# Modulation blocks inside the norms of a diffusion backbone: the eight contraction chunks of a block spread over four 32-column groups of TensorE's array

**Trace summary.** The page is one execution under the profiler, slowest core; times in us unless marked ns, Lnnn a source line. Parts: engine busy times, 40 slices in busy tenths (PEclk is TensorE's granted clock), DMA queues, the critical chain, the costliest instruction groups (busy, mean ns, idle before and its releaser), DMA issues. The chain is left out here.

```text
span 5851.5 us, 89758 instructions
## 1 busy us (share of the span) xinstructions
PE 4634.7 (79%) x32848; PEld 2589.0 (44%) x32848; DVE 3250.2 (56%) x7082; ACT 1582.0 (27%) x4481; POOL 1626.6 (28%) x1404
## 2 busy tenths in 40 slices
PE   7897999994668788787888787697864887888876
PEld 1344888883343343333333332154633333333322
DVE  2325555553466666666666664282334666666664
ACT  0003333330023333332333232112401333323332
POOL 0000000000024444444444455000001444444453
PEclk8999999997879999999999999898777999999999
DMA  7435222229579999999999999632126999999998
GB/s 281 152 86 157 74 78 74 79 55 265 174 294 418 407 418 420 400 419 400 420 392 418 414 408 420 233 93 88 62 104 243 418 419 409 420 397 420 401 420 347
DMA packets 549182, 1696.90 MB, mean 290 GB/s; under 512 B 69346, under 2 KB 345106, under 8 KB 378772
## 3 DMA queue, kind: packets, MB, share of 16 engines
q0 software_dynamic: 184320, 1342.26, 55.7%
q1 hardware_dynamic: 309876, 312.60, 16.4%
q10 hardware_dynamic: 54560, 36.71, 2.0%
HBM read 1587.52 MB, written 103.96 MB: 289 GB/s over the span
## 5 line engine op out<-in xcount | busy, mean ns | idle before, releaser
L2260 PE MATMUL pe_sum<-pe_ring,pe_spread 128*128 128x512 f32 x5120 | 2395.3, 613 | 680.0 <-ACT pe_spread L2320 598.7
L2199 POOL DMA_INDIRECT pe_ring<-in_experts,pe_chosen x1280 | 1570.4, 1227 | 2954.4 <-PE pe_sum L2260 1511.3
L2447 DVE CUSTOM_DVE_ANT_0 pe_junk<-pe_ring,pe_h 128x1024 f32<-128x1024 f32 x1280 | 1567.6, 1225 | 1117.7 <-DMA pe_ring<-in_experts,pe_chosen 1046.9
L2260 PEld LDWEIGHTS pe_sum<-pe_ring,pe_spread 128*128 128x128 f32 x5120 | 942.0, 193 | 2003.9 <-issue 1002.0
L2312 ACT ACTIVATE pe_ge<-pe_dots 128x2 f32<-128x2 f32 x640 | 130.1, 203 | 2166.1 <-DVE pe_dots L2447 2166.0
L2320 ACT ACTIVATE pe_spread<-ident,pe_w 128x128 f32<-128x128 f32 x1280 | 444.0, 394 | 60.0 <-ACT pe_w L2315 2.0
L2231 PEld LDWEIGHTS pe_pq<-pe_hT,pe_wq 128*128 128x128 f32 x2560 | 318.0, 197 | 111.6 <-issue 71.8
L2231 PE MATMUL pe_pq<-pe_hT,pe_wq 128*128 128x128 f32 x2560 | 317.4, 280 | 39.1 <-DMA pe_hT<-scratch_h_feat 39.1
L2315 ACT ACTIVATE pe_w<-pe_prob,pe_ge 128x1 f32<-128x1 f32 x1280 | 307.0, 287 | 22.0 <-ACT pe_ge L2312 1.3
L900 POOL COPY rk_value<-rk_raw 128x256 f32<-128x256 f32 x24 | 10.6, 441 | 980.4 <-DMA rk_vec<-scratch_vecs 542.6
L678 PE MATMUL pj_ps<-pj_w,pj_xm 128*128 128x512 f32 x512 | 219.9, 592 | 0.0
(11 more groups left out here) (300 smaller groups left out, 5075.1 us busy)
## 6 DMA issues: line engine op xcount, KB each, us to landing
norm_mix0jw<-in_ada_w SPq DMA_DIRECT2D x12, 2048.0 KB, 8.7
rk_raw<-scratch_parts SPq DMA_DIRECT2D x48, 512.0 KB, 5.3
scratch_parts<-pj_o SPq DMA_DIRECT2D x42, 512.0 KB, 3.7
pe_ring<-in_experts,pe_chosen POOLq DMA_INDIRECT x1280, 17.5
pe_wq<-in_peer_wq SPq DMA_DIRECT2D x16, 1024.0 KB, 13.6
norm_mix1jw<-in_ada_w SPq DMA_DIRECT2D x8, 2048.0 KB, 9.4
scratch_mb<-rk_mbo SPq DMA_DIRECT2D x48, 256.0 KB, 3.1
gc_w<-in_gla_w_in SPq DMA_DIRECT2D x24, 512.0 KB, 4.4
```

The costliest lines, as they stand in the source:

```text
L2199: pool.indirect_dma_start(ring[j % RING][:, :], None, table, bass.IndirectOffsetOnAxis(ap=chosen[:, j:j + 1], axis=0)).then_inc(gathered[j ...
L2260: last = pe.matmul(sums[half][:, :], spread_w[o % DIAGS][:, :], ring[o % RING][:, D + half * 512:D + half * 512 + 512], start=(o == 0), st ...
L2447: dve.tensor_tensor_reduce(junk[:, :], ring[j % RING][:, 0:D], h[:, :], 1.0, 0.0, ALU.mult, ALU.add, dots[:, j:j + 1]).then_inc(dotted, 1)
```

**Old kernel.**

- median of 3 runs (lowest, highest): 5853.04 us (5849.63, 5855.77)
- the profiled execution, and its span: 5853.3 us, 5851.5 us
- PE, DVE, ACT, POOL busy: 4634.7, 3250.2, 1582.0, 1626.6 us
- matmuls of the jobs, first norm: x192, busy 86.5 us
- matmuls of the jobs, norm of layer 1: x128, busy 61.6 us
- jobs' weight loads, first norm: x12 of 2048.0 KB, median 8.7 us from issue to landing
- jobs' weight loads, norm of layer 1: x8 of 2048.0 KB, median 9.4 us
- HBM over the whole span: 289 GB/s

**Computes.**

```python
D_MODEL = 1024; DEPTH = 2            # 512 latent and 256 context tokens, float32
silu_c, silu_cc = jax.nn.silu(c), jax.nn.silu(c_ctx)
for i in range(DEPTH):
    mod_l = jnp.split((silu_c @ ada_w[i] + ada_b[i])[:, None, :], 6, axis=-1)   # (1,1024) @ (1024,6144)
    mod_c = jnp.split(silu_cc @ ada_w[i] + ada_b[i], 6, axis=-1)
    h_l = rms_norm(x, norm_mix[i]) * (1 + mod_l[1]) + mod_l[0]                  # ada_modulate
    h_c = rms_norm(ctx_s, norm_mix[i]) * (1 + mod_c[1]) + mod_c[0]
    ...
```

**Modification.** Chunk c of a job's contraction goes to output partitions 32 x (c mod 4) of one PSUM bank, at the matching column position of the array, so that chunks c and c + 4 accumulate there. VectorE then copies the bank (128 x 512) to SBUF, a matmul with a 128 x 2 matrix of ones and zeros (`pick`) adds the four partial sums into a second bank, and the bias is added from there. The sum of job m - 1 is issued after the chunks of job m. At the start of the stage VectorE clears both banks and builds `pick` in three additions.

```diff
--- before.py
+++ after.py
@@ -290,7 +290,10 @@
         job_w = [sb(f"{tag}jw{n}", [P, KD, ADA_BLOCK]) for n in range(JOB_BUFS if jobs else 0)]
         job_b = [sb(f"{tag}jb{n}", [2, ADA_BLOCK]) for n in range(len(jobs))]
         job_o = [sb(f"{tag}jo{n}", [2, ADA_BLOCK]) for n in range(len(jobs))]
-        job_ps = [held.enter_context(nc.psum_tensor(f"{tag}jps{n}", [2, ADA_BLOCK], F32)) for n in range(JOB_BUFS if jobs else 0)]
+        job_ps = [held.enter_context(nc.psum_tensor(f"{tag}jps{n}", [P, ADA_BLOCK], F32)) for n in range(2 if jobs else 0)]
+        job_sum = [held.enter_context(nc.psum_tensor(f"{tag}jsum{n}", [2, ADA_BLOCK], F32)) for n in range(2 if jobs else 0)]
+        job_parts = [sb(f"{tag}jp{n}", [P, ADA_BLOCK]) for n in range(2 if jobs else 0)]
+        pick = sb(f"{tag}pick", [P, 2])
         segments = SEGMENTS[1:] if which == 3 and layer == DEPTH - 1 else SEGMENTS
         gain_sb = sb(tag + "g", [P, D])
         factors = [sb(f"{tag}f{seg}", [P, D]) for seg in range(2)]
@@ -298,12 +301,13 @@
         bufs = [(sb(f"{tag}x{a}", [P, D]), sb(f"{tag}sq{a}", [P, D]), sb(f"{tag}st{a}", [P, 4]), sb(f"{tag}h{a}", [P, D]),
                  sb(f"{tag}hT{a}", [P, KD, P]), held.enter_context(nc.psum_tensor(f"{tag}ps{a}", [P, KD, P], F32)))
                 for a in range(2)]
-        with twin_stage(nc, "vectors_loaded", "factored", "ahead_loaded", "jb_loaded", "j_multiplied", "j_added", "j_stored",
+        with twin_stage(nc, "vectors_loaded", "factored", "ahead_loaded", "jb_loaded", "j_multiplied", "j_added", "j_stored", "j_ready", "j_moved", "j_summed",
                         *[f"jw_loaded{n}" for n in range(JOB_BUFS)], "loaded", "squared", "rooted", "norm", "turned", "copied",
                         "h_stored", "stored") as (block, sems):
-            vectors_loaded, factored, ahead_loaded, jb_loaded, j_multiplied, j_added, j_stored = sems[0][:7]
-            jw_loaded = sems[0][7:7 + JOB_BUFS]
-            sems = [s[7 + JOB_BUFS - 3:] for s in sems]
+            (vectors_loaded, factored, ahead_loaded, jb_loaded, j_multiplied, j_added, j_stored, j_ready, j_moved, j_summed
+             ) = sems[0][:10]
+            jw_loaded = sems[0][10:10 + JOB_BUFS]
+            sems = [s[10 + JOB_BUFS - 3:] for s in sems]
             PAIRS_HERE = sum(hi - lo for _, lo, hi in segments) // 2
             jobs_of = [[m for m in range(len(jobs)) if m * PAIRS_HERE // max(len(jobs), 1) == n] for n in range(PAIRS_HERE)]
 
@@ -321,19 +325,53 @@
                         n += 1
 
             def job_tensor(pe, m):
+
+
                 buf = m % JOB_BUFS
                 pe.wait_ge(jw_loaded[buf], 16 * (m // JOB_BUFS + 1))
-                if m >= JOB_BUFS:
-                    pe.wait_ge(j_added, m - JOB_BUFS + 1)
+                if m == 0:
+                    pe.wait_ge(j_ready, 5)
+                if m >= 2:
+                    pe.wait_ge(j_moved, m - 1)
                 for c in range(KD):
-                    last = pe.matmul(job_ps[buf][:, :], act[:, c, :], job_w[buf][:, c, :], start=(c == 0), stop=(c == KD - 1))
+                    at = 32 * (c % 4)
+                    last = pe.matmul(job_ps[m % 2][at:at + 2, :], act[:, c, :], job_w[buf][:, c, :], start=(c < 4),
+                                     stop=(c >= 4), tile_position=(0, at))
                 last.then_inc(j_multiplied, 1)
+                if m:
+                    job_total(pe, m - 1)
+                if m == len(jobs) - 1:
+                    job_total(pe, m)
+
+            def job_total(pe, m):
+                pe.wait_ge(j_moved, m + 1)
+                if m >= 2:
+                    pe.wait_ge(j_added, m - 1)
+                pe.matmul(job_sum[m % 2][:, :], pick[:, :], job_parts[m % 2][:, :], start=True, stop=True).then_inc(j_summed, 1)
+
+            def job_first(dve):
+                for ps in job_ps:
+                    dve.memset(ps[:, :], 0.0).then_inc(j_ready, 1)
+                for q in range(3):
+                    dve.tensor_tensor(pick[:, :], pick[:, :] if q else ident[:, 0:2], ident[:, 32 * q + 32:32 * q + 34], ALU.add
+                                      ).then_inc(j_ready, 1)
+                    dve.wait_ge(j_ready, 3 + q)
 
             def job_vector(dve, m):
                 if m == 0:
                     dve.wait_ge(jb_loaded, 16 * len(jobs))
                 dve.wait_ge(j_multiplied, m + 1)
-                dve.tensor_tensor(job_o[m][:, :], job_ps[m % JOB_BUFS][:, :], job_b[m][:, :], ALU.add).then_inc(j_added, 1)
+                if m >= 2:
+                    dve.wait_ge(j_summed, m - 1)
+                dve.tensor_copy(job_parts[m % 2][:, :], job_ps[m % 2][:, :]).then_inc(j_moved, 1)
+                if m:
+                    job_added(dve, m - 1)
+                if m == len(jobs) - 1:
+                    job_added(dve, m)
+
+            def job_added(dve, m):
+                dve.wait_ge(j_summed, m + 1)
+                dve.tensor_tensor(job_o[m][:, :], job_sum[m % 2][:, :], job_b[m][:, :], ALU.add).then_inc(j_added, 1)
 
             def loads(sp):
 
@@ -449,6 +487,8 @@
 
             @block.vector
             def _(dve):
+                if jobs:
+                    job_first(dve)
                 dve.wait_ge(vectors_loaded, 16 * (1 + 2 * len(segments)))
                 for seg, _, _ in segments:
                     dve.scalar_tensor_tensor(factors[seg][:, :], factors[seg][:, :], 1.0, gain_sb[:, :], ALU.add, ALU.mult
```

**Effect.** The edit saved 0.72% of the run time.

The change took 5810.1 us, median of 4 runs (5801.11 to 5820.56), beside 5851.34 us before (5847.72 to 5855.77): a ratio of 0.9928, 95% interval 0.9915 to 0.9940, or 41 us less. The profiled execution, 5801.11 us with a span of 5799.1 us, is the fastest of the four.

What follows compares the result with a forecast made beforehand. The prediction took TensorE's jobs to bound both norms, with weights then limiting too. Savings of 39 us in the first norm and 32 in the second summed to 71 us, giving 5782 us, 5766 to 5815 in 8 cases of 10.

Steps and rivals of the forecast that it cites:

- TensorE's jobs bound both norms before: Both norms: TensorE sets the pace, a pair's four jobs taking 28.30 us for 64 records, so savings there shorten the kernel.
- The size of the overlap: a factor near two, 3.5 us a job: Norm jobs: records in different column groups run together, about 3.5 us a job instead of 7.1, not a factor of four.
- The added work is mostly hidden: Per job, a sum matmul (0.9 us) and a VectorE copy (0.7 us) are mostly hidden behind the next job.
- the case that column groups don't overlap: Strongest way to slower: no overlap at 512 columns; sums and tails add about 22 us, 5875 us; chance of slower 0.08.
- 39 us from the first norm and 32 us from the other: First norm ends near 131 us, 39 us earlier; second norm takes 49 instead of 78 us, taken as 32 saved.
- some 3 us for the fourth weight block: First norm: some 3 us of waiting, beside three stretches of 14 us, two gaps of 8 and 2 for the last sum.
- 5 us of waits: Second norm: 5 us of waits beside 28 us of jobs and 16 of gaps, 49 us in all.
- 3 us were taken on top of the 29 us: Second norm: 32 us saved was taken, as a better overlap still helps there, though its terms gave 49 instead of 78.
- The weight queue limits too: 63 us for twelve blocks, all done near 129 us: First norm: twelve 2.1 MB blocks at 401 GB/s take 63 us; with 6 MB of tokens and results the queue ends near 129.
- Short stretches at the lower clock cost a few us: Norm jobs: short stretches after waits may run at the lower clock (0.50), costing a few us.

**Why the prediction was right, and where it was off.**

**The main cause.** The kernel is 41 us faster because matmuls in different column groups of the array run at the same time. With all chunks of a job in one group and everything else of the change kept, the kernel took 5876.9 us beside 5855.9 before, 21 us slower, and a job came every 7.73 us; with four groups it comes every 2.58 us and the kernel took 5810.1 beside 5851.3. Both norms together shrank by 43.5 us in the profiled executions, close to the 41 us of the medians.

**TensorE's jobs bound both norms before.** Right. Before, a pair's 64 matmul records stood back to back in 28.30 us, and the next pair's work waited for them.

**The size of the overlap: a factor near two, 3.5 us a job, since the two records of a chunk share a group.** The overlap is there; the factor was mis-sized. Four groups are full in every step of 0.43 us: 16 records in 4 steps, 1.7 us, and 2 more steps for the sum. With the chunks spread over two groups a job with its sum took 4.30 us, which is 3.4 us and the sum's 0.9, the very job that the prediction counted on, and the kernel had then a ratio of 0.9921 against 0.9919 with four in the same comparison. So the wrong factor did not matter for the time: either way a job is shorter than the 5.2 us in which its weights come (2.1 MB at 401 GB/s). That four groups also left the longest store waiting longer, 41.5 us against 31.3, may have taken back part of their lead.

**The added work is mostly hidden.** Half right. VectorE's copy is hidden. The sum matmul is not, on TensorE: it takes two of six steps. With no overlap the added work cost 21 us, near the 22 us that the prediction gave for the case that column groups don't overlap.

**39 us from the first norm and 32 us from the other.** This is the step that failed: 26 and 17 us came (107.4 to 81.2 us, 83.7 to 66.4 us). The sum for the first norm had one wait, some 3 us for the fourth weight block, and the one for the other norm had 5 us of waits (and 3 us were taken on top of the 29 us that it gave). The term that both lacked is the store of the transposed tiles. Faster jobs release weight loads sooner (from 71.6 us instead of 74.9 us), so the loads overlap the store, and the store's small packets take turns with large ones (504 against 504 packets from 76 to 94 us, 7.47 against 0.26 MB). It landed after up to 41.1 us instead of at most 9.7, and the second pair's copies, the chunk sums behind them and the next weight loads waited: TensorE stood still for 13.4 us in the first norm and for 14.8 us in the other. In the first norm the rest of the sum nearly came out: the first four jobs took 17.0 us with their wait (14 and 3 counted), and the gaps between the pairs' jobs 8 us each. For the four jobs that is partly luck, since shorter jobs and a longer wait (4.7 us) cancelled. With three buffers for that tile, so that nobody waits for the store, the kernel was 61 us faster than before (ratio 0.9891, interval 0.9874 to 0.9907), and the norms were shorter by 34.2 us (107.4 to 73.2) and 23.6 us (83.7 to 60.1). The same buffers in the kernel before brought nothing (ratio 1.0001), so the wait is made by the change. Weight loads in 2 KB packets brought the longest store down to 18.8 us, which shows the cause of the delay; the kernel took 5807.9 us, no less than the change, as the weights then came later (waits of 6.9, 5.6 and 5.0 us for them in the first norm). That each DMA engine takes turns between the queues packet by packet is also what the Trainium skill says in "DMA: Bandwidth & Descriptors", section "Queues, rings and completion order"; the packet counts here agree.

**The weight queue limits too: 63 us for twelve blocks, all done near 129 us.** Right, once no store is waited for: with three buffers for the transposed tile the first norm's last block was there at 129.5 us. In the change it came only at 139.0 us, since TensorE's stop held back the release of the loads. Mis-sized were the waits that the limit makes: with three buffers the pairs' last jobs waited 5.3, 3.4 and 2.7 us, 11.4 us in all where 3 were counted, though the shorter jobs gave part of that back. With these buffers the norms gave 34.2 and 23.6 us where 39 and 32 were predicted, and this remainder of 13 us was not traced to its causes one by one.

**Short stretches at the lower clock cost a few us.** Right. The jobs behind a wait for weights ran at a granted clock of 0.50 to 0.53, the 1.2 GHz level, and took 3.4 to 3.6 us for 16 records instead of the 2.40 us of a job elsewhere in that norm, some 1 us more each.

The range, 5766 to 5815 us, held the 5810 near its upper end: the direction and the cause of the gain were right, and the point was too low by 28 us. Of these, 13 to 20 us are the wait behind the store, which no term of the sum had. That the range still held the time is owed to its width.

**What to carry to other kernels.**

When an engine that sets the pace is made 2.7 times faster (7.1 to 2.58 us a job), ask which transfers will now be under way at the same time: here large loads, released sooner, fell together with a small store, and a single buffer behind that store cost 13 to 20 us of the gain. Compare a job's new time with the time in which its data come (5.2 us a block here, 2.1 MB at 401 GB/s): once it is shorter, expect little from more overlap. Here two column groups (4.30 us a job) did as well as four (2.58 us). When a store of short rows shares the DMA engines with loads of long rows, give the store's buffer enough depth; cutting the loads into packets of 2 KB helped the store here (18.8 us at most instead of 41.1) but took from the loads, and the kernel was no faster for it.

**What the runs showed of the hardware.**

- Float32 matmuls with 512 moving columns and all 128 rows overlap fully across column groups: one, two and four groups gave 7.73, 4.30 and 2.58 us a job with its sum, which is 18, 10 and 6 steps of 0.43 us. Both records of a chunk go to the same group, and that cost no extra step.
- TensorE's weight loads for different column groups overlap each other too: eight of some 85 ns each lie within 0.11 us in the rows above, though all use the same 128 rows. The Trainium skill says in "TensorE: Matmul & The Clock Gate", Part 3, section "The mechanism", that a weight load overlaps matmuls under way only when the row group differs. The traces here show otherwise: in the kernel before, 64 matmul records stand back to back in 28.30 us (0.44 us each) with a weight load of 0.09 us every 0.43 us among them, all on the same 128 rows and the same columns (two of these rows stand below). And column groups alone are enough for matmuls to overlap. The same page gives 2.38 times for three column tiles; four gave 7.73 / 2.58 = 3.0 times here with the sum in it.

```profile
70.83 0.09 PEld L329 LDWEIGHTS norm_mix0jps<-norm_mix0jw,cond_act 128*2 128x2 f32 x1 [0.34 <-issue]
71.26 0.09 PEld L329 LDWEIGHTS norm_mix0jps<-norm_mix0jw,cond_act 128*2 128x2 f32 x1 [0.34 <-issue]
```

- While both queues have work, the DMA engines serve them packet for packet: 504 to 504 packets with 16 KB on one side, 1014 to 994 with 2 KB packets there. So the store's share of the bandwidth was set by the other queue's packet size: 0.26 MB in 18 us beside 16 KB packets, 0.50 MB in 6 us beside 2 KB ones.
- Loads in 2 KB packets moved fewer bytes in all than loads in 16 KB packets: 392 against 421 GB/s from 75 to 98 us.
